# A weight piece moved from before four attentions to behind them, and the sine with it

## The edit

In `feed` of both engines the last projection before each of the four attentions no longer splits the piece 2c+4 of its chunk c; the `feed` calls at the attention's end split it as the first of theirs. The sine of the position angles (`rope`), taken by ScalarE with the last projection of the first attention, now stands between that attention and the experts.

```diff
@@ -1944,7 +1944,8 @@
                         last.then_inc(emptied[use.u % 2], 1)
                     if between is not None:
                         between(j)
-                    feed(2 * use.chunk + 5)
+                    if use is not proj[-1]:
+                        feed(2 * use.chunk + 5)
 
             def running_sums(j):
 
@@ -1952,9 +1953,6 @@
                 if j == 1:
                     se.wait_ge(later_loaded, 16 * N_LATER)
                     nc.scalar.activation(thin_high[:, 1], thin[:, 1], ACT.Copy).then_inc(thin_high_made, 1)
-                elif j == 5:
-                    se.wait_ge(turns_ready, 1)
-                    nc.scalar.activation(rope[:], ropew[:], ACT.Sin).then_inc(rope_ready, 1)
                 if j == 0:
                     copy_out(cumq[:], use, pair(use)[:, 0:TB * HEADS].rearrange("p (b h) -> p b h", b=TB))
                     wait_emptied(se, use)
@@ -1971,6 +1969,8 @@
 
             by_token(plan.a_proj, running_sums)
             attention(plan.att_a, P, qT_area)
+            se.wait_ge(turns_ready, 1)
+            nc.scalar.activation(rope[:], ropew[:], ACT.Sin).then_inc(rope_ready, 1)
             experts(plan.moe0, 0)
 
             lt = plan.latents
@@ -2014,7 +2014,10 @@
                     high_of(hT_high[:, 2:6, :], plan.cqT[0], 4, cols[:, BQ_G:BQ_G + 4])
                     high_of(hT_high[:, 6:8, :], plan.cqT[1], 2, cols[:, BQ_G + 4:BQ_G + 6])
             for j, use in enumerate(plan.uq):
-                copy_chunk(tokpair(b_q)[:, :, j * 512:(j + 1) * 512], use, tokpair(pair(use)[:, :]))
+                feed(2 * use.chunk + 4)
+                copy_out(tokpair(b_q)[:, :, j * 512:(j + 1) * 512], use, tokpair(pair(use)[:, :]))
+                if j < 2:
+                    feed(2 * use.chunk + 5)
                 for g in ((0,), (1,), (2, 3))[j]:
                     key = plan.att_b.k[g]
                     copy_out(quads_of(b_kT, g)[0:QK_B], key, quads(pair(key)[:, :])[0:QK_B])
@@ -2652,7 +2655,8 @@
                     turns()
                 if j >= 2:
                     masks_of(j - 1)
-                feed(2 * c + 5)
+                if j < 5:
+                    feed(2 * c + 5)
             link(taken(3))
 
             attention(plan.att_a, P, kT_area, o_area, HD ** -0.5,
@@ -2761,7 +2765,7 @@
             rope_queries(1)
             b_taken(2)
             link(b_taken(3))
-            feed(2 * plan.uq[2].chunk + 5)
+            feed(2 * plan.uq[2].chunk + 4)
             attention(plan.att_b, QK_B, b_kT, b_o, QK_B ** -0.5,
                       lambda g, qb: spread(chunked[:, P:S] if qb == 0 else chunked, 1, 4))
             feed(2 * plan.att_b.wo[1] + plan.att_b.ahead)
@@ -2797,7 +2801,7 @@
                     heads = area.rearrange("p (h d) -> p h d", d=HD)
                     last = V.tensor_tensor(heads, heads, spread(rs[:, a.qk_stat[i] % 2, 0:32], 2, HD), ALU.mult)
                 last.then_inc(qk_ready, 1)
-                feed(2 * a.proj[5].chunk + 5)
+                feed(2 * a.proj[5].chunk + 4)
                 if nth == 0:
                     ve.wait_ge(rel_loaded, 16)
                 attention(a.att, P, kT_area, o_area, HD ** -0.5,
```

## The computation

```python
def first_block(x, c, positions, ...):
    for layer in range(DEPTH):                       # 2 layers
        ...
        mix = forgetting_attention(h, ...)           # layer 0
        mix = latent_attention(h, ..., cos, sin)     # layer 1: rotary tables of the positions
        x = x + g1[:, None, :] * mix
        ...
        x = x + g2[:, None, :] * grouped_moe(h, router_w, router_bias, ...)
    return rmsnorm(x, final_norm_g)

def second_block(x, ...):
    for i in range(DEPTH_2):                         # 4 layers: retention, moba, diff, retention
        ...
        x = x + m
        x = x + _squared_relu_mlp(_rmsnorm(x, norm2[i]), w_up[i], w_down[i])

def _moba_mixer(h, w_in, q_norm_w, k_norm_w, w_out, rel_bias):
    q, k, v = jnp.split(h @ w_in, 3, axis=-1)
    ...                                              # norms of q and k, scores, softmax, times v
    return (o @ w_out)
```

## The kernel as it stood

| | |
|---|---|
| median of 3 runs | 2724.21 us (2710.43 to 2724.91) |
| the profiled execution | 2707.92 us, span 2706.1 us |
| TensorE busy (PE) | 2487.4 us, 92% |
| VectorE busy (DVE) | 1673.4 us, 62% |
| ScalarE busy (ACT) | 1317.7 us, 49% |
| mean granted TensorE clock | 0.969 of full |
| chain of waits, by engine | PE 64%, DVE 16%, DMA 8%, ACT 7%, issue 4% |

### Profiler output for the unedited kernel

The page is one execution under the profiler, slowest core; times in us unless marked ns, Lnnn a source line. Parts: engine busy times, 40 slices in busy tenths (PEclk is TensorE's granted clock), DMA queues, the critical chain, the costliest instruction groups (busy, mean ns, idle before and its releaser), DMA issues.

```text
span 2706.1 us, 32875 instructions
## 1 busy us (share of the span) xinstructions
PE 2487.4 (92%) x13426; PEld 2129.2 (79%) x13426; DVE 1673.4 (62%) x1486; ACT 1317.7 (49%) x1794; POOL 92.0 (3%) x121
## 2 busy tenths in 40 slices
PE   4988999898888999998999999799997999999999
PEld 3867777787777777777878997689975899887898
DVE  6757888785757777775544555655556555644554
ACT  3544776343545766643444444544445444444443
POOL 1000000010000000000000000000001000000000
PEclk9997999998997999999999999999999999999999
DMA  8713999993624988873535584335542455563553
GB/s 279 247 60 135 339 346 331 338 313 108 237 79 138 324 289 293 303 259 120 192 124 174 183 268 140 125 124 188 188 160 87 140 190 186 162 201 125 171 187 125
DMA packets 231301, 539.89 MB, mean 200 GB/s; under 512 B 21072, under 2 KB 29808, under 8 KB 231152
## 3 DMA queue, kind: packets, MB, share of 16 engines
q1 hardware_dynamic: 208992, 471.82, 50.9%
q0 software_dynamic: 15520, 59.77, 6.2%
q10 hardware_dynamic: 6640, 6.20, 1.2%
HBM read 533.54 MB, written 4.19 MB: 199 GB/s over the span
## 4 chain that ended last, share of the span: by engine, by line
PE 64%; DVE 16%; DMA 8%; ACT 7%; issue 4%; POOL 1%; SPq 1%; ACTq 0%; DVEq 0%
DVE w_low L2067 7%; PE pair L958 6%; PE pair L960 6%; PE Y L1074 6%; PE pair L966 6%; PE Y L1076 6%; PE Y L1084 5%; PE pair L991 4%; PE pair L992 4%; PE pair L997 4%; DMA raw<-in_exp_w_down 4%; ACT w_high L1639 3%; DMA raw<-in_exp_w_gate 2%; PE Y L1346 2%; PE Y L1348 2%
## 5 line engine op out<-in xcount | busy, mean ns | idle before, releaser
L2067 DVE TENSOR_TENSOR w_low<-raw,w_high 128x2048 fp32r<-128x2048 f32 (+3 forms) x456 | 1022.0, 2247 | 624.3 <-ACT w_high L1639 619.7
L1639 ACT ACTIVATE w_high<-raw 128x1024 fp32r<-128x1024 f32 (+3 forms) x912 | 911.0, 1038 | 794.8 <-PE Y L1084 203.4
L958 PE MATMUL pair<-hT_high,w_high 128*128 128x256 f32 x1280 | 315.2, 286 | 14.3 <-DVE hT_low L2123 14.3
L960 PE MATMUL pair<-hT_low,w_high 128*128 128x256 f32 x1280 | 314.6, 285 | 0.0
L958 PEld LDWEIGHTS pair<-hT_high,w_high 128*128 128x128 f32 x1280 | 248.8, 194 | 17.1 <-DVE hT_low L2123 15.8
L991 PE MATMUL pair<-w_high,hT_high 128*128 128x512 f32 (+1 forms) x612 | 241.2, 395 | 14.0 <-DVE hT_low L2123 8.7
L960 PEld LDWEIGHTS pair<-hT_low,w_high 128*128 128x128 f32 x1280 | 248.9, 194 | 0.9
L992 PE MATMUL pair<-w_high,hT_low 128*128 128x512 f32 (+1 forms) x612 | 240.1, 393 | 0.0
L1076 PE MATMUL Y<-w_high,gated_low 128*128 128x512 f32 x528 | 205.8, 390 | 0.0
L1074 PE MATMUL Y<-w_high,gated_high 128*128 128x512 f32 x528 | 205.7, 390 | 0.0
L1346 PE MATMUL Y<-w_high,gated_high 128*128 128x512 f32 x320 | 133.6, 418 | 39.6 <-DVE gated_low L2383 35.0
(11 more groups left out here) (364 smaller groups left out, 3688.1 us busy)
## 6 DMA issues: line engine op xcount, KB each, us to landing
raw<-in_exp_w_gate SPq DMA_DIRECT2D x128, 512.0 KB, 4.7
raw<-in_exp_w_up SPq DMA_DIRECT2D x128, 512.0 KB, 5.1
raw<-in_exp_w_down SPq DMA_DIRECT2D x128, 512.0 KB, 4.9
raw<-in_w_up SPq DMA_DIRECT2D x128, 512.0 KB, 4.7
raw<-in_w_down SPq DMA_DIRECT2D x128, 512.0 KB, 4.4
work<-in_w_mod POOLq DMA_DIRECT2D x48, 1024.0 KB, 7.7
raw<-in_ret_w_in SPq DMA_DIRECT2D x96, 512.0 KB, 4.7
raw<-in_ret_w_out SPq DMA_DIRECT2D x32, 512.0 KB, 4.0
```

Of the source, the lines that this page charges most:

```text
L958: nc.tensor.matmul(ps[:, f, :], high[:, k, f * P:(f + 1) * P], hT_high[:, kk, :], start=(kk == 0 and f % 2 == 0), stop=False)
L960: nc.tensor.matmul(ps[:, f, :], high[:, k, f * P:(f + 1) * P], hT_low[:, kk, :], start=False, stop=False)
L1639: nc.scalar.activation(w_high[:, s % HIGH, part], raw[:, s % RAW, part], ACT.Copy).then_inc(high_ready, 1)
L2067: V.tensor_tensor(w_low[:, s % HIGH, 0:n], part, w_high[:, s % HIGH, 0:n].bitcast(F32), ALU.subtract).then_inc(low_ready, 1)
```

## Timing with the edit

| | before | after |
|---|---|---|
| median | 2719.09 us (2706.54 to 2726.16, 20 runs) | 2704.71 us (2699.06 to 2714.88, 20 runs) |
| the profiled execution | 2707.92 us, span 2706.1 | 2706.76 us, span 2705.0 |
| mean granted TensorE clock of it | 0.969 | 0.967 |

A forecast was written before the change was run, and what follows sets the result against it. It took TensorE to bound the kernel almost everywhere (92% busy). Terms 4.3 - 2.3 + 2.2 - 2.3 + 6.8 = 8.7 us, plus 1 for the clock: 2724 - 10 = 2714 us, between 2699 and 2726.

The forecast's parts named there:

- within 0.5% as the likeliest case: Whole kernel: time within 0.5% of before, chance 0.60; faster by over 0.5% had 0.33, slower by over 0.5% 0.07.
- The copies: Start of each of the four attentions: TensorE waits for the copies of queries and keys out of PSUM.
- the waits: TensorE's idle time before the scores: 5.69 us in the first attention, 4.83 in third and fourth, shortened to 1.4.
- the give-back: Behind the first two attentions: VectorE bounds the modulation sums and the update of x, so 2.3 us come back each time.
- the term for the clock: TensorE's clock: the shorter gaps may save some of the low clock, 1 us added to the gain.
- The scores of the first attention start 4.3 us nearer to the transposes: First attention: scores start 1.4 us behind the transposes instead of 5.69, 4.3 us gained.
- 3.4 us each in the third and fourth: Start of third and fourth attention: idle time of 4.83 us shortened, about 3.4 us gained each, 6.8 in all.
- 2.2 us in the second: Start of the second attention: VectorE's three subtractions of 6.70 us become two, 2.2 us less.
- No stall of TensorE behind the attention: Behind the attention: the piece is split while TensorE multiplies the first half of the output weights; no stall there.
- The strongest way to the other side: Output products of all four attentions: 13 slow products each, 3 us, fall anew, 12 us in all, giving 2726 us.

## Review

### Why the prediction was right

It forecast 2714 us, 10 us or 0.4% less, within 0.5% as the likeliest case. Measured were 2704.71 against 2719.09 us, ratio 0.996: about 11 us. The level was 9 us too high, since the kernel before takes 2719 in the median of 20 runs and not the 2724 of its first three, and since the gain by the medians is 14 us; the range of 2699 to 2726 held it. The copies, the waits and the give-back came as forecast; the term for the clock did not.

The main cause of the outcome: in the third and fourth attention VectorE and ScalarE no longer split a weight piece ahead of the copies that the scores wait for. TensorE's wait there fell from 4.83 and 5.00 to 1.50 and 1.43 us, and with the change made in these two alone the kernel had a ratio of 0.9971 (0.9953 to 0.999), some 8 us of the 11, though with an interval of 3 to 13. In its trace TensorE was 9.0 us sooner through the two starts and lost nothing of it there. In the first two attentions 7.4 us are gained at the starts, and 2.2 to 2.3 us are given back at each of the two updates by VectorE's order; with the change in these two alone the ratio was 0.9989 (0.997 to 1.0008).

Point by point:

- *The scores of the first attention start 4.3 us nearer to the transposes.* Right: the wait fell by 4.26 us, 5.69 to 1.43. With the sine moved alone it fell by 1.57; with VectorE's subtraction moved alone it fell by 2.70 and ended with ScalarE's copy instead. The load of the sine's table was not between the transposes' end and the scores, as the prediction had it: it began at 133.65, 1.5 us ahead of that end, and cost its time by holding the rounding back. On the sine's part, the Trainium skill (ScalarE: Activation LUTs, What ACT_TABLE_LOAD costs) says that a load of a table takes about 1.28 us and that a drain of about 1.38 us comes on top. The trace has the 1.28 of the load. No drain shows in this place: the 1.57 us that came free are that load and the sine's 0.26.
- *3.4 us each in the third and fourth.* Right: 3.33 and 3.57 us.
- *2.2 us in the second.* Right: TensorE got through the start 2.1 us sooner, with 4.50 us of subtractions where there were 6.70.
- *No stall of TensorE behind the attention.* Right: ahead of its output products TensorE waits 0.73 us in three attentions and 2.10 us in the fourth, as in the kernel before, and inside them for nothing. Two pieces of output weights were ready, and the third was split while it multiplied by the first two.
- *2.3 us come back at each of the first two updates, since VectorE bounds there.* The mechanism is right: TensorE's wait for the second row of modulation sums grew from 3.2 to 5.4 us. With one subtraction put behind the first row, into a wait of 2.81 us for a transfer, the stretch from VectorE's first subtraction to the update fell from 19.3 back to 17.1 us, and the kernel had a ratio to before of 0.9937 (0.9916 to 0.9959). By the clock more than that came back: from the scores of the first attention into the router 4.4 to 5.9 us in three traces, where the traces with VectorE's old or later order lost nothing. In two of the three the extra 2 us or more were not lost behind the update: TensorE's first output products, ahead of it, ran 6.8 us at half clock. Behind the second attention 4.5 to 7.7 us came back, but with the sine moved alone, and nothing changed there, it was 6.6, so what lies beyond the 2.3 us is not shown to come from the change.
- *1 us more from the clock.* This is the term that was mis-sized. It is two terms of opposite sign. At the starts the clock stayed up, and the four starts together gave 16.4 us (5.3, 2.1, 4.4 and 4.6), some 3 us more than the waits and the subtraction account for (4.26, 2.2, 3.33 and 3.57). The slow products behind the third attention were fewer after the change too (1.2 us), but as many fewer in the kernel in which only the first two attentions were changed (1.4 us), so that is no effect of the change. Behind the first two updates TensorE's longer wait was followed by longer stretches at half clock in some traces, which took several us. The net size is better read from all executions than from single traces. The mean granted clock was 0.963 in 27 executions of the kernel before and 0.965 in 10 of the changed kernel on the same chip, 0.964 with the third and fourth attention changed alone, 0.962 with the first two alone, and 0.967 with the one subtraction later. From 0.9633 and 0.9652, 0.0019 of 2717 us, the clock gave about 5 us: an estimate that takes the share of the clock that was missing as time lost, with an interval of roughly 1 to 9. So 1 us was probably too little, and a sum close to the measured 11 does not confirm this term; that the forecast gain of 10 us fell so near to it is partly luck.
- *The strongest way to the other side: slow products fall anew on the output products of all four attentions, 12 us.* It did not come so. In the two traces of the change these products took 1.5 and 2.8 us more behind the first attention, 1.6 and 0.0 more behind the second, 1.3 less in both behind the third, and the same behind the fourth: under 2 us in all.

The granted clock behind the second update, 30 us from 812, where 1.00 is 2.4 GHz and 0.50 is 1.2; the columns are the busy time of TensorE, its weight loads, VectorE, ScalarE and GpSimd, and then the clock, the share of the DMA engines and GB/s. Kernel before:

```profile
812.00:842.00 30.00, 20.24 (x127) 18.45 (x126) 20.75 (x58) 8.90 (x16) 0.91 (x2) 0.71 0.04 11
```

Kernel after:

```profile
812.00:842.00 30.00, 22.20 (x108) 20.67 (x109) 17.49 (x39) 8.90 (x16) 0.91 (x2) 0.54 0.04 13
```

With one subtraction later:

```profile
812.00:842.00 30.00, 22.54 (x131) 20.88 (x132) 20.04 (x69) 10.17 (x19) 0.91 (x2) 0.73 0.14 46
```

With the sine moved alone, where TensorE's wait was as short as before (3.10 us):

```profile
812.00:842.00 30.00, 23.31 (x117) 21.63 (x116) 17.66 (x40) 8.89 (x16) 0.91 (x2) 0.60 0.05 18
```

After the change this was 0.54 against 0.71, and TensorE made 108 products in the 30 us where it had made 127. But the kernel with only the sine moved also had 0.60 there. Behind the first update, in the 30 us from 200, the clock was 0.77 in the kernel before; with waits of 5.4 to 5.6 us it was 0.54 in one trace of the change, 0.77 in the other, and 0.77 with the first two attentions changed alone. So a long wait went with a low clock behind the second update (0.53 to 0.54 in all three traces) and not behind the first, and a short one does not exclude it. How much of the clock's loss the change causes is left open; the later subtraction shows only that 2.2 to 2.3 us of each give-back are VectorE's order.

### What to carry to other kernels

Work that is done early "because the buffer is free" is not free if it stands on an in-order engine ahead of a copy that the bottleneck waits for: look at the row in which TensorE waits, and at what the releasing engine did just before. Then follow the moved work to where it lands: here the same subtraction cost nothing behind two attentions and 2.3 us behind two others, because there VectorE itself set the next step, while a wait for a transfer with room for it lay 6 us further on. A gain at a start counts only if nothing downstream ends at its old time.

### What the runs showed of the hardware

Taking TensorE's wait away gave more than the wait. At the third attention's start the 24 score products took 3.91 us before and 2.23 after. The granted clock of the 16 us there, kernel before:

```profile
1719.00:1735.00 16.00, 9.49 (x66) 8.29 (x66) 10.20 (x11) 8.81 (x28) 0.00 (x0) 0.79 0.50 183
```

With the change in the third and fourth attention alone, scores at 1723.07 against 1723.69:

```profile
1719.00:1735.00 16.00, 10.63 (x94) 8.54 (x92) 11.81 (x14) 10.04 (x30) 0.00 (x0) 1.00 0.50 185
```

In the three traces in which TensorE waited 4.8 to 5.0 us at these two starts the clock fell to half for 6.8 us there each time; in the four with a wait of 1.4 to 1.5 us it did not fall. With VectorE's subtraction moved alone the waits were 2.47 and 2.54 us, and the clock fell for 3.4 us at both. The Trainium skill (TensorE: Matmul & The Clock Gate, What's actually happening) says that "the default state is throttled, and activity releases the throttle"; by that, a shorter wait saves slow products behind it as well, and these rows agree. The Trainium skill, in the same section, has the point of transition depend on where in the chip's own window the first product falls. That the clock differs from run to run under the same program these traces show, though not the reason: behind the first update the same change, with nearly the same wait (5.38 and 5.58 us), had one stretch of 27.3 us at half clock in one trace, and one of 10.2 followed by shorter ones of 3.4 in the other.
